# A forgetting-attention kernel: probabilities of twelve heads transposed by VectorE in 32x32 squares, and retention scores with two-piece operands

### Which function is being tuned?

```python
def fox_branch(x, w_in, b_f, q_gain, k_gain, w_out):      # forgetting layer, 16 heads of 128
    q, k = rms_norm(heads(q), q_gain), rms_norm(heads(k), k_gain)
    c = cumsum(log_sigmoid(f_logit + b_f))
    s = q @ k.T * scale + c[:, None] - c[None, :]          # causal
    p = softmax(s)
    return ((p @ v) * silu(gate)) @ w_out

def retention_branch(x, w_in, w_out):                      # 8 heads, q and k of 256, v of 512
    q, k = rotary(q), rotary(k) * 256 ** -0.5
    o = sum over keys of (q @ k.T) * decay * v             # causal decay, chunk by chunk
    return (group_norm(o) * silu(gate)) @ w_out
```

### What was edited?

The probabilities of the twelve heads in `fox_group` no longer pass through TensorE. After the division VectorE transposes `p_sb` into `p_turned` (a part of `kT`), which turns every 32x32 square but leaves it in its place. Then sixteen copies of 32 partitions by 3x32 elements carry the squares to `pT`: eight on ScalarE (`p_move`) and eight on VectorE, four of each in r = 3 and four in r = 4. "V" moves from r = 4 to r = 5 and waits for both engines (`p_sb` from ScalarE, `p_step` from VectorE), and the gate and the pieces of y move by one as well. `HEAD_LATE[1]` goes from 3 to 2. The retention scores take the late keys' high piece once against both pieces of the queries, side by side in 256 columns (`qk_parts`), so the late tile is two matmuls of 256 columns and two of 128, and VectorE adds the two halves.

```diff
-HEAD_LATE = {1: 3, 2: 1, 3: 1}
+HEAD_LATE = {1: 2, 2: 1, 3: 1}
+P_MOVES = {3: range(0, 4), 4: range(4, 8)}
...
+        def p_square(k):
+            a, b = k // 4, k % 4
+            out = pT[QUAD * b:QUAD * (b + 1)].rearrange("p (c a q) -> p c a q", c=3, a=4)[:, :, a]
+            return out, p_turned[QUAD * a:QUAD * (a + 1), :, b, :]
...   TensorE, "V"
                     pe.wait_ge(A.p_sb, n.at(1))
+                    if what == "VS":
+                        pe.wait_ge(A.p_step, n.at(1, 2))
...
+            SQUARES_AT = {1: "S", 5: "VS"}
...   TensorE, retention "S"
-                    for o, keys, queries in ((M[2][:, 0:S], slice(0, P), slice(0, S)), (M[2][:, S:S + P], slice(P, S), slice(P, S))):
-                        for dt in range(2):
-                            q, k = 2 * h + dt, 4 + 2 * h + dt
-                            mm(o, qk_hi[:, k, keys], qk_hi[:, q, queries], dt == 0, False)
-                            mm(o, qk_hi[:, k, keys], qk_lo[:, q, queries], False, False)
-                            done = mm(o, qk_lo[:, k, keys], qk_hi[:, q, queries], False, dt == 1)
+                    low_high = M[2][:, S:2 * S].rearrange("p (a s) -> p a s", a=2)
...   (early keys as before)
+                    for dt in range(2):
+                        q, k = 2 * h + dt, 4 + 2 * h + dt
+                        mm(low_high, qk_hi[:, k, late], qk_parts[:, :, q, late], dt == 0, False)
+                        done = mm(low_high[:, 0, :], qk_lo[:, k, late], qk_hi[:, q, late], False, dt == 1)
...   ScalarE
+            def p_move(n, h, ks):
+                for k in ks:
+                    if k == 0:
+                        act.wait_ge(fox.p_step, n.at(0, 2) + 1)
+                        if h > 0:
+                            act.wait_ge(fox.y_mm, n.at())
+                    done = a_(*p_square(k), ACT.Copy)
+                    if k == 7:
+                        done.then_inc(fox.p_sb, 1)
...   VectorE, r = 2
                         done.then_inc(A.normal, 1)
+                        if squares:
+                            v.wait_ge(A.normal, m.at(1))
+                            if m.some():
+                                v.wait_ge(A.p_sb, m.at())
+                            V.transpose(p_turned.rearrange("p c b q -> p (c b q)"), p_sb).then_inc(A.p_step, 1)
+                    elif r in P_MOVES and squares:
+                        if r == 3:
+                            v.wait_ge(A.p_step, m.at(0, 2) + 1)
+                            if h > 0:
+                                v.wait_ge(A.y_mm, m.at())
+                        for k in P_MOVES[r]:
+                            done = V.tensor_copy(*p_square(8 + k))
+                        if r == 4:
+                            done.then_inc(A.p_step, 1)
...   VectorE, retention
-                        V.tensor_tensor(s_hi[:], M[2][:, 0:3 * P], decay, ALU.mult)
-                        V.tensor_tensor(s_sb[:], M[2][:, 0:3 * P], decay, ALU.mult).then_inc(r_s_parts, 1)
+                        V.tensor_copy(s_sb[:, S:], M[2][:, S + P:2 * S]).then_inc(r_s_parts, 1)
+                        V.tensor_tensor(s_hi[:, 0:S], M[2][:, 0:S], decay[:, 0:S], ALU.mult)
+                        V.tensor_tensor(s_sb[:, 0:S], M[2][:, 0:S], decay[:, 0:S], ALU.mult)
+                        V.tensor_tensor(s_sb[:, S:], M[2][:, S:S + P], s_sb[:, S:], ALU.add).then_inc(r_s_parts, 1)
+                        V.tensor_tensor(s_hi[:, S:], s_sb[:, S:], decay[:, S:], ALU.mult)
+                        V.tensor_tensor(s_sb[:, S:], s_sb[:, S:], decay[:, S:], ALU.mult).then_inc(r_s_parts, 1)
```

More of the change, by code:

```diff
@@ L272, in mixers_kernel @@
         s_hi, s_lo = (rounded(n, arena_at + D * 4 + k * 3 * P * 4, 3 * P) for k, n in enumerate(("s_hi", "s_lo")))
-        qk_hi, qk_lo = rounded("qk_hi", arena_at + 4096 * 4, 8, S), rounded("qk_lo", qk_at, 8, S)
+        apart = (arena_at - qk_at) // 4 + 4096
+        qk_parts = rounded("qk_parts", arena_at + (4096 + 8 * S - 2 * apart) * 4, 2, apart)[:, :, apart - 8 * S:]\
+            .rearrange("p a (g s) -> p a g s", g=8)
+        qk_lo, qk_hi = qk_parts[:, 0, :, :], qk_parts[:, 1, :, :]
         acc_banks = ctx.enter_context(nc.psum_tensor("acc", [P, 4, COL], F32))
@@ L796, in att_step @@
                     done.then_inc(A.p_mm, 1)
-                elif what == "V":
+                else:
                     if h == 0:
@@ L807, in _, with att_slots @@
             ATT_AT = {0: "T", 1: "S", 3: "PT", 4: "V"}
-            def att_slots(A, n, group, blk0, stride=STRIDE, late=0):
+            SQUARES_AT = {1: "S", 5: "VS"}
+            def att_slots(A, n, group, blk0, stride=STRIDE, at=ATT_AT, late=0):
                 def step(s):
                     for h in range(GROUP):
-                        if s - late - stride * h in ATT_AT:
-                            att_step(A, ATT_AT[s - late - stride * h], n.plus(h), h, group, blk0)
+                        if s - late - stride * h in at:
+                            att_step(A, at[s - late - stride * h], n.plus(h), h, group, blk0)
                 return step
@@ L1035, in fox_group @@
                 n = Count(-4, 4, i)
-                step = att_slots(fox, n, Count(i - 1), blk, STRIDE, HEAD_LATE[i])
+                step = att_slots(fox, n, Count(i - 1), blk, STRIDE, SQUARES_AT, HEAD_LATE[i])
                 for b in range(3):
@@ L1266, in _, with att_step @@
             none = lambda s: None
-            def att_step(A, what, n, h, gq, gk):
+            def att_step(A, what, n, h, gq, gk, squares):
+                m = Count(h) if A is fox else n
                 if what == "E":
@@ L1277, in att_step @@
                     act.wait_ge(A.maxed, n.at(1))
-                    if h > 0:
-                        act.wait_ge(A.p_mm, n.at())
+                    if h > 0 and squares:
+                        act.wait_ge(A.p_step, n.at(0, 2))
+                    elif h > 0:
+                        act.wait_ge(A.p_mm, m.at())
                     for t in range(TOK):
@@ L1288, in att_step, with squares_slots, step @@
                     a_(pT, M[2][:, 0:3 * P], ACT.Copy).then_inc(A.p_sb, 1)
+            def p_move(n, h, ks):
[7 more added lines that the diff above has]
+                        done.then_inc(fox.p_sb, 1)
+            def squares_slots(n, y0, late):
+                def step(s):
+                    for h in range(GROUP):
+                        m, r = n.plus(h), s - late - STRIDE * h
+                        if r == 6:
+                            act.wait_ge(fox.y_sb, m.at(1))
+                            a_(y_hi[:, y0 + h, :], y_att, ACT.Copy).then_inc(fox.y_hi, 1)
+                        elif r == 2:
+                            att_step(fox, "P", m, h, G_FQ, G_FK, True)
+                        elif r in P_MOVES:
+                            p_move(m, h, P_MOVES[r])
+                return step
             def att_slots(A, n, gq, gk, y0, gated, stride=STRIDE, late=0):
@@ L1636, in fox_group @@
                 blk = Count(FOX_B + 5 - FOX_PER, FOX_PER, i)
-                step = both(att_slots(fox, Count(-4, 4, i), G_FQ, G_FK, 0, True, STRIDE, HEAD_LATE[i]), fox_move(Count(0, 1, i)))
+                step = both(squares_slots(Count(-4, 4, i), 0, HEAD_LATE[i]), fox_move(Count(0, 1, i)))
                 if i == 1:
@@ L1937, in _, with att_slots @@
             NORM_LINKS = 6
-            def att_slots(A, n, y0, forget, head0, mask, stride=STRIDE, late=0):
+            def att_slots(A, n, y0, forget, head0, mask, stride=STRIDE, late=0, squares=False):
                 def one(h, r):
@@ L1973, in one @@
                         done.then_inc(A.normal, 1)
-                    elif r == 4 and forget:
+                        if squares:
[12 more added lines that the diff above has]
+                            done.then_inc(A.p_step, 1)
+                    elif r == 4 + squares and forget:
                         v.wait_ge(A.y_mm, m.at(1))
@@ L1978, in one @@
                         V.tensor_tensor(y_att, M[3][:, 0:S], gate_cols[:, h, :], ALU.mult).then_inc(A.y_sb, 1)
-                    elif r == (5 if forget else 4):
+                    elif r == 4 + forget + squares:
                         v.wait_ge(A.y_hi, m.at(1))
@@ L1983, in one, with step @@
                         low.then_inc(A.y_lo, 1)
-                def step(s, parts=range(6)):
+                def step(s, parts=range(7)):
                     s = s - late
```

19 lines of the change are left out of this document (14 added, 5 removed).

### Where does the old version spend its time?

How to read it: one execution, slowest core, us unless ns; L and a number is a source line. 1 busy time by engine, 2 the same in 40 slices (tenths; PEclk the granted TensorE clock), 3 DMA queues, 4 the chain that set the end, 5 groups by cost and what they waited for, 6 DMA issues and landing times.

```text
span 2296.3 us, 30268 instructions
## 1 busy us (share of the span) xinstructions
PE 2282.4 (99%) x10508; PEld 1896.5 (83%) x10508; DVE 1598.6 (70%) x2113; ACT 1397.9 (61%) x1981; POOL 48.6 (2%) x60
## 2 busy tenths in 40 slices
PE   9999999999999999999999999999999999999998
PEld 8888888888888888888888888888888888888886
DVE  6687576767777666679577676787657557556667
ACT  6444556867777777675475555556656636646642
POOL 1000000000000000000000000000000000000000
PEclk9999999999999999999999999999999999999999
DMA  9566546666666666665665656555656656665654
GB/s 313 155 182 212 165 156 184 197 188 200 192 193 192 193 192 193 191 193 183 220 192 173 186 175 190 175 195 173 199 178 182 192 175 183 202 188 175 195 170 171
DMA packets 220781, 434.02 MB, mean 189 GB/s; under 512 B 13456, under 2 KB 13744, under 8 KB 219904
## 3 DMA queue, kind: packets, MB, share of 16 engines
q1 hardware_dynamic: 218704, 422.50, 60.2%
q0 software_dynamic: 1536, 9.75, 1.2%
q10 hardware_dynamic: 432, 0.31, 0.0%
HBM read 430.30 MB, written 2.11 MB: 188 GB/s over the span
## 4 chain that ended last, share of the span: by engine, by line
PE 95%; DVE 2%; issue 2%; ACT 1%; POOL 0%; DVEq 0%; ACTq 0%; POOLq 0%
PE acc L599 90%; PE mix L599 4%; DVE w_lo L1801 1%; PE mix L694 0%; ACT w_hi L1167 0%; PE mix L795 0%; ACT arena L1167 0%; DVE res L1823 0%; PE mix L774 0%; DVE arena L2273 0%; DVE arena L2278 0%; DVE res L2703 0%; DVE ssq L1919 0%; DVE tmp L1918 0%; PE mix L1084 0%
## 5 line engine op out<-in xcount | busy, mean ns | idle before, releaser
L599 PE MATMUL acc<-w_hi,x_both 128*128 128x512 f32 x4320 | 1360.0, 392 | 0.0
L1801 DVE TENSOR_TENSOR w_lo<-raw,w_hi 128x1024 fp32r<-128x1024 f32 x787 | 957.7, 1221 | 515.0 <-ACT w_hi L1167 509.7
L1167 ACT ACTIVATE w_hi<-raw 128x1024 fp32r<-128x1024 f32 (+1 forms) x793 | 837.4, 1057 | 586.6 <-PE acc L599 561.2
L599 PEld LDWEIGHTS acc<-w_hi,x_both 128*128 128x128 f32 x4320 | 810.9, 188 | 168.1 <-DVE x_both L2519 0.3
L599 PE MATMUL acc<-w_lo,x_both 128*128 128x512 f32 x2160 | 840.7, 389 | 0.0
L599 PEld LDWEIGHTS acc<-w_lo,x_both 128*128 128x128 f32 x2160 | 405.8, 188 | 82.4
L599 PE MATMUL acc<-w_hi,y_hi 128*128 128x512 f32 x800 | 314.7, 393 | 0.3 <-DVE res L1823 0.3
L599 PE MATMUL acc<-w_hi,y_lo 128*128 128x512 f32 x800 | 311.7, 390 | 0.0
L599 PE MATMUL acc<-w_lo,y_hi 128*128 128x512 f32 x800 | 311.3, 389 | 0.0
L599 PEld LDWEIGHTS acc<-w_hi,y_hi 128*128 128x128 f32 x800 | 150.2, 188 | 31.6 <-DVE res L1823 0.7
L599 PEld LDWEIGHTS acc<-w_hi,y_lo 128*128 128x128 f32 x800 | 150.1, 188 | 31.6
(11 more groups left out here) (240 smaller groups left out, 1324.7 us busy)
## 6 DMA issues: line engine op xcount, KB each, us to landing
raw<-in_ret_w_in SPq DMA_DIRECT2D x192, 512.0 KB, 4.0
raw<-in_w_up SPq DMA_DIRECT2D x176, 512.0 KB, 4.4
raw<-in_fox_w_in SPq DMA_DIRECT2D x128, 512.0 KB, 3.6
raw<-in_w_down SPq DMA_DIRECT2D x88, 512.0 KB, 4.2
raw<-in_w_in SPq DMA_DIRECT2D x78, 512.0 KB, 3.6
raw<-in_ret_w_out SPq DMA_DIRECT2D x64, 512.0 KB, 4.2
raw<-in_w_out SPq DMA_DIRECT2D x32, 512.0 KB, 3.8
raw<-in_fox_w_out SPq DMA_DIRECT2D x32, 512.0 KB, 3.9
```

The lines of the kernel that those rows point to most:

```text
L599: return nc.tensor.matmul(o, l, r, start=start, stop=stop)
L1167: return nc.scalar.activation(o, i_, f, **kw)
L1801: V.tensor_tensor(lo, raw[:, g.base % RAW, :], hi, ALU.subtract).then_inc(lo_done, 1)
```

### How long did it take before?

| what | value |
|---|---|
| median of 3 runs | 2297.98 us |
| the profiled execution | 2298.16 us, of which 2296.3 us is its span |
| TensorE busy | 2282.4 us, 10508 matmuls |
| VectorE busy | 1598.6 us |
| ScalarE busy | 1397.9 us |
| granted clock of TensorE | 0.999 of 2.4 GHz |

### Did it help?

About level: a run takes 0.24% more time than it did.

The changed kernel takes 2303.2 us (median of 10 runs, 2301.45 to 2304.6); the kernel before, on the same chip, takes 2297.86 (10 runs, 2297.39 to 2298.23). The ratio is 1.0024, with a 95% interval of 1.0016 to 1.0032: slower by 5.3 us. That is clear of zero, but the interval holds the 0.2% (4.6 us) up to which the prediction spoke of no change. The prediction said 2299.7, with 2295 to 2304 as its range, and held no change for the likeliest case (0.70) and a loss beyond it for 0.16; the measured time lies near the upper end of the range.

A forecast was written before the change was run, and what follows sets the result against it. TensorE, busy for 2282.4 of 2296.3 us, was taken as the bound. From 2297.98, gains of 4.5, 0.6 and 1.6 and waits of 7.0 and 1.4 gave 2299.7 us, with 2295.0 to 2304.0 for eight times in ten.

The forecast's parts named there:

- the likeliest case: Whole kernel: no change beyond about 0.2%, forecast and variants between 2296.4 and 2302.4 us; chance 0.70.
- TensorE's gains: Forgetting layer: twelve heads without "PT" save 0.38 us each, 4.5 us, and the first group's wait 0.6 more.
- The retention scores: Late tile of the retention scores: 0.2 us saved a head, 1.6 us for eight heads, VectorE's added instructions hidden.
- The price of the squares: 32x96 copies in the forgetting layer: 210 ns on VectorE, 0.28 us on ScalarE; the 128x384 transpose 0.55 us.
- The rival of dearer squares: Copies stay at 285 ns on VectorE, 417 on ScalarE: 2302.4 us; chance of slower, together with the granted clock, 0.16.
- The waits in the last heads: Last head of each group: "V" waits 2.3 us for VectorE's late copies, 7.0 us for three groups with semaphores.
- The sign that was named: TensorE's waits show weight loads of "V" released by VectorE's copies, three near 2.3 us and one near 1.4.
- The first head: First head of the first group: "V" waits 1.33 us for VectorE's split, gates and copies, 1.4 with the semaphore.
- the granted clock: Falls to 1.2 GHz in the 2.3 us waits, one slot a group, 8.2 us: 2307.9; chance of slower overall 0.16.
- The faster rival: VectorE's copies cheap enough or something earlier in its queue: waits vanish, gain of 6.7 stays, 2291.3 us; chance 0.14.
- The rule against this edit: Transposing on TensorE keeps all of the 4.5 us on the full engine; time stays at 2298.0 but for the retention part.

The follow-up runs named there:

- the fillings: The changed kernel with ten or five unread identity matmuls on TensorE ahead of the wait of "V" in the three last heads: 2299.57 and 2299.61 us.

### Why the prediction came out as it did

**TensorE's gains: right.** "PT" was put at 0.38 and measures 0.39. The wait of the first group was put at 0.6 and measures 0.68, which is what 0.91 - 0.23 gives; the prediction had rounded it down. The period of a middle head was put at 14.97. The chain of the changed kernel gives 1215.23 - 1200.27 = 14.96:

```profile
1200.27 0.66 PE mix L611 x4
1200.93 10.90 PE acc L611 x48
...
1215.23 0.66 PE mix L611 x4
```

**The retention scores: right.** 0.2 a head was taken, 0.23 measures, at the upper end of its bounds (1.8 of 1.4 to 1.9 in all). The added work on VectorE stayed hidden: the low piece starts 3.15 us behind "S", and "O" comes well after.

```profile
1707.52 0.56 DVE L2652 TENSOR_TENSOR s_lo<-s_sb,s_hi 128x384 fp32r<-128x384 f32 x1
```

**The price of the squares: right.** The groups by shape of the changed kernel (busy us, mean ns of one) give 217 ns for 210, 282 for 280 and 579 for 550:

```profile
L1187 ACT ACTIVATE heads<-kT 32x96 f32<-32x96 f32 x96 | 27.1, 282 | 3.8 <-DVE kT L2027 2.5
L2034 DVE COPY heads<-kT 32x96 f32<-32x96 f32 x96 | 20.9, 217 | 1.7
L2027 DVE STREAM_TRANSPOSE kT<-heads 128x384 f32<-128x384 f32 x12 | 6.9, 579 | 0.4
```

Four copies fill 0.90 to 0.92 us, one behind the other, and the split behind them starts only when they have ended (1240.93 + 0.90, then 1241.84). The Trainium skill, "VectorE: DVE Perf Modes", Two Vector instructions with no wait between them, states this of an instruction whose input or output starts in another group of 32 partitions than the last one's: it starts only when all before it have finished. The trace agrees. The rival of dearer squares (285 ns on VectorE, 417 on ScalarE) falls.

**The waits in the last heads: the mechanism and the place right, 0.3 too small each.** Of the 2.3 us predicted, 2.54 is the delay of "V" in the third group (1478.31 - 1475.54 - 0.23), and TensorE's restart makes it 2.6. The list on VectorE is longer by 0.1 than my sum: the transpose delays by 0.63 for 0.59, the first four copies by 1.03 for 0.97. The semaphore takes another 0.1, from the end of the copies to "V". Three groups: 7.9 for 7.0. That the norm's place is the cause is shown by moving it. The sign that was named came only in part: the profile puts one of the four waits down to VectorE's copies and marks the three long ones "issue".

**The first head: right, 0.25 too small.** 1.4 was predicted, though the terms as they stand give 1193.40 + 1.13 + 1.22 + 0.88 = 1196.63, so 1.29 and not 1.33 before the semaphore. The wait is 1.4 and costs 1.65 of the path:

```profile
1196.63 0.89 PE L611 MATMUL mix<-heads,z 128*128 128x256 f32 x4 [1.41 <-DVE heads L2034]
```

**The step that failed: the granted clock, which I had put among the rivals at a low chance.** The prediction named the right event, the clock falling to 1.2 GHz in a wait of 2.3 us, and priced it at a whole slot at half speed in each group, 3 x 2.73 = 8.2. Measured are two places of three and 1.6 us each, 3.1 in all: the clock stays low for 3.4 us, in which TensorE does, by an estimate, half of what it does at 2.4 GHz. My price was taken from the slot, without a row for it, and the chance from a mean clock of 0.999 over a span in which the longest wait was 0.9 us. That mean says nothing of a wait more than twice as long. What the mean could not tell should have been left open, as a second case with a weight of its own: 2299.7 without falls, 2303 or 2304 with them. With the fillings the falls are gone and 2299.57 and 2299.61 us are measured; so without them the forecast's 2299.7 holds to 0.1 us. That is in part luck: gains of 7.2 and the 0.5 of the retention layer's start, for 6.7, stand against waits of 9.5 for 8.4.

The sum as it measures, from the profiled execution before: 2298.16 - 4.7 - 0.7 - 1.8 + 7.9 (waits) + 3.1 (clock) + 1.65 - 0.5 (start of the retention layer, not predicted) = 2303.1, where 2303.13 was measured.

**The faster rival** fell at what it was asked for: nothing in VectorE's queue stood earlier than I had read. But the gain behind it was there. With the norm moved and the gate behind the copies, 5.8 of the 7.2 us came out; of the rest, 0.5 is the first head's and 0.25, 0.25 and 0.23 are those of the three last heads.

**The rule against this edit.** The Trainium skill, "VectorE: DVE Perf Modes", Rules for kernel authors, says to transpose 128x128 on TensorE when the result may go to PSUM. For the change as it stood the rule's side was the better one, 2296.2 with the retention part alone against 2303.2. For the change with the norm moved out of the way it wasn't: 2292.0. What decided is not the price of the transpose but what else stood in VectorE's queue ahead of the copies.

### What carries over to other kernels?

When work goes from the full engine to one that is idle for 30%, look for the few slots in which that engine has other work queued between the new work's input and its deadline; twelve heads gained 0.39 us each here and four of them gave back 9.5 us in waits and 3.1 by the clock. Before giving up such an edit, move what stands in the queue: two small moves turned +5.3 us into -5.8. And a wait of TensorE has two prices, its length and what the granted clock does behind it, so a wait that is longer than any in the trace leaves the second open from zero to the cost of a stretch at half speed.

### What I had not expected of the hardware

- An idle stretch of 2.36 to 2.38 us was followed by a granted clock of 0.50 for about 3.4 us in two of three places, in both profiled executions, while idle stretches of 1.15 to 1.41 us (the output chunk with the norm later, the wait with five matmuls, the first head) were followed by 1.00. One fall costs 1.6 us. Why the third place was spared is open: the wait there is as long (2.38 us).
- A float32 matmul of the identity by itself stands in the trace as two, each of about 0.12 us at 128 columns: ten took 2.39 us.
- Useless matmuls in a wait that can't be avoided gained 3.6 us (2303.17 to 2299.57), and five did as much as ten (2299.61).
